# Stage one of a hybrid convolution and expert layer, cut in two over all tokens, with weights stored as one run a partition

## The chip, the cores and the metric

The kernel runs on eight cores of one Trainium2 chip. Each core computes one prompt of 2048 tokens and 16 of the 128 sample sequences (4 tokens each): 2112 tokens in all, with no exchange between cores. Every core holds its own copy of all weights in HBM. The time is the device time of the slowest core, in microseconds (us). Engines are named as in the profile: PE (matrix products; PEld its weight loads), DVE (vector), ACT (activations, by function tables that have to be loaded), POOL (GpSimd, which here mostly issues casting and indirect DMAs) and SP (which issues plain DMAs).

## The reference

```python
def _layer(x, c, buf_a, buf_b, ...):
    mod = silu(c) @ w_ada + b_ada                        # 6 x 1024 columns
    sh1, sc1, gt1, sh2, sc2, gt2 = split(mod)
    h = rmsnorm(x, norm1_g) * (1 + sc1) + sh1
    b_a, c_a, h_a, v_b, g_b, mg_a, mg_b = split(h @ w_in)     # 5 x 512, 2 x 1024 columns
    y_a = (b_a * causal_dwconv3(c_a * h_a)) @ w_out_a
    conv_b = causal_dwconv31(v_b * sigmoid(g_b))
    y_b = silu(layernorm(conv_b + bias)) @ w_out_b       # over 512 channels
    merged = sigmoid(mg_a) * y_a + sigmoid(mg_b) * y_b
    x = x + gt1 * (merged @ w_o)
    h2 = rmsnorm(x, norm2_g) * (1 + sc2) + sh2
    return x + gt2 * hier_moe(h2)     # 4 groups, best group, its best 2 of 4 SwiGLU experts (256 wide)
```

A final rmsnorm gives the outputs; the last inputs of both convolutions are outputs too. There is one layer. Weights and activations arrive as float32.

## The kernel before, in words

Tokens are worked on in five passes: four of 448 prompt tokens and a last one of 256 prompt and 64 sample tokens. Channels lie on partitions in eight chunks of 128. Weights are loaded by POOL in blocks of 256 columns (512 for w_out_a and w_out_b), 512 KB each as bf16, cast by the DMA; w_ada has 24 such blocks, w_in 18. A block of w_in, w_ada, w_o, w1 or w3 is read from HBM in 1024 runs of 1 KB.

Every engine runs its own list of instructions, written out in order by the functions `tensor`, `scalar`, `vector`, `gpsimd` and `sync`; they meet by semaphores. `on.wait_ge(signal, tag)` waits until the instruction with that tag is done, `landed(...)` is a DMA's semaphore. PSUM's eight banks are handed out in turn (`Ring`), and each is free again when the evacuation named with it is done.

*Start.* `load_mod` brings w_ada blocks 0 to 7 through four buffers (`ring4`, block hb waits for the product of block hb - 4); their products give shift and scale of the first norm. Ten blocks of w_in for stage one (`w1b`, order `W1ORD`) follow on the same queue.

*Stage one* (L388 by `proj`) takes pass after pass. In each, the list `S1` has 20 projections: gate and value of the long convolution (evacuated by ACT L731 and DVE L956 into `ub`), then what the short convolution needs (L736, L739, L969), then the short convolution on PE (L399 to L403) and its product `za` (L993). Between the projections stand the next pass's squares (ACT L688), their sum (PE L380), the root (L693, L695) and the modulated norm (DVE L936, then ACT L700 into `hT`), and in passes 1 and 2 eight more w_ada blocks each (L370, `ORDER1`). The gate blocks are asked for during and after the last passes.

*Long convolution.* After the last pass, SP moves `ub` into `uT` (48 DMAs, L1509 and L1511), which puts 16 groups of 32 channels and four phases on the partitions; PE then does nine products for each of the 16 groups (L458, L464) with weights that DVE builds (L948), and sums for the layer norm (L445, L446, L474). `uT` and `ring4` share addresses.

*Layer norm and remap.* DVE `z_norm` (L1031, L1033) and ACT `z_out` (swish, L773) run over the 16 groups, with the 16 gate projections of pass 0 and their sigmoids (L777) two groups apart between them. SP moves the result back by 16 DMAs (L1524, `remap_out`). Only then does POOL ask for `woa`, `wob` and `wo` (L1405 to L1408).

*Token passes.* For each pass: gates (pass 1 on), the two branch products (L563, L573), the merge on DVE (L1040 to L1046), w_o (L589), x2 (L1053) and its store to HBM (L1550). Beside pass i stand the second norm (L486, L782 to L794, L1072), router, ranks and slots of pass i - 1; the normalised rows go to HBM (`h2rows`), the slots by indirect DMA (L1422).

*Experts.* For 16 experts POOL gathers 416 rows each (L1445, two experts ahead), PE transposes them (L614) and does the three products (L626, L630, L643); results go to HBM (L1565). Weights (L1413 to L1415) have five sets of buffers: five experts ahead, each load behind the last product of the expert whose buffers it takes. *End.* The two results of each token are gathered (L1467), weighted and added (L666, L1338), normalised (L1353) and stored (L1581).

```python
def load_expert(ex):
    slot = ex % NWS
    done = landed("expert", slot)
    pool.dma_start(out=wA[slot][:], in_=w1_d[ex].rearrange("(kc p) f -> p kc f", p=128)).then_inc(*done.mark(ex))
...
for ex in range(NE):
    if ex + 2 < NE:
        load_slots(ex + 2)
    if ex + NWS < NE:
        on.wait_ge(mm, ("y", ex, 3, 1))
        load_expert(ex + NWS)
```

Of the kernel before, what the change touches and what calls it, by code (L numbers as in the profile page):

```python
# [16 lines left out]
D = 1024  # L17
# [88 lines left out]
def program(known):  # L106
# [20 lines left out]
    w_ada_d = din("w_ada", [D, 6 * D])  # L127
    w_in_d = din("w_in", [D, D_IN])
    w_oa_d = din("w_out_a", [512, D])
    w_ob_d = din("w_out_b", [512, D])  # L130
    w_o_d = din("w_o", [D, D])
    wr_d = din("wr", [128, NDC * 32])
    w1_d = din("w1", [NE, D, DE])
    w3_d = din("w3", [NE, D, DE])
    w2_d = din("w2", [NE, DE, D])
# [10 lines left out]
    x2_d = nc.dram_tensor("x2s", [128, NDC, NT], F32).ap()  # L146

    w_ada_v = w_ada_d.rearrange("(kc p) n -> p kc n", p=128)
    w_in_v = w_in_d.rearrange("(kc p) n -> p kc n", p=128)
    w_oa_v = w_oa_d.rearrange("(kc p) n -> p kc n", p=128)  # L150
    w_ob_v = w_ob_d.rearrange("(kc p) n -> p kc n", p=128)
    w_o_v = w_o_d.rearrange("(kc p) n -> p kc n", p=128)
    xT_dv = xT_d.rearrange("p (c t) -> p c t", c=NDC)
    yT_dv = yT_d.rearrange("p (c t) -> p c t", c=NDC)

    es = ExitStack()
    with es:
# [44 lines left out]
        gbig = al("gbig", [128, NDC, 64], F32)  # L202
        gtmp = gbig[:, 0, :]
# [5 lines left out]
        aD = take(40960)  # L209
        aE = take(30720)  # L210
        aF = take(14336)
# [4 lines left out]
        w1b = [al("w1b%d" % i, [128, NDC, 256], BF16, off=aD + 4096 * i) for i in range(10)]  # L216
        xs1 = [al("xs0", [128, NDC, PW], F32, off=aF), al("xs1", [128, NDC, PW], F32, off=aE)]
        ring4 = [al("ring%d" % i, [128, NDC, 256], BF16, off=aE + 14336 + 4096 * i) for i in range(4)]
        tmp = al("tmp", [128, 2, PW], F32)
        aG = cur["o"] - 3584  # L220
        rstd = al("rstd", [128, PW], F32)
        ca = al("ca", [128, 2, PW], F32)
        sg = al("sg", [128, 2, PW], F32)
        ua = al("ua", [128, 4, 4, 113], BF16)
        uas = al("uas", [128, 4, 4, 32], BF16)
        ba = al("ba", [128, 4, PW], BF16)
        dga = al("dga", [128, 12, 128], BF16)
        nap_t = al("nap_t", [128, 4, 2], F32)
        nbp_t = al("nbp_t", [128, 4, 4, 8], F32)
        nas_t = al("nas_t", [128, 4, 2, NSEQ_S], F32)  # L230
        nbs_t = al("nbs_t", [128, 4, 4, NSEQ_S], F32)
        aGe = cur["o"]
# [1654 lines left out]
```

## Time and profile before

| | us |
|---|---|
| median of 3 runs (1099.88 to 1129.01) | 1112.18 |
| profiled execution | 1111.43 |
| its span on the slowest core (core 2) | 1109.9 |
| spans of the eight cores | 1081.5 to 1109.9 |
| PE busy in that span | 749.6 (68%) |
| DVE, ACT, POOL busy | 447.6, 370.6, 237.3 |
| read from HBM, written | 153.74 MB, 36.42 MB |

All rows are of core 2, the slowest. Busy PE time counts pipelined products and is no measure of PE at its peak; idle time of an engine costs something only where another waits for it. The bytes of a DMA queue, and the GB/s of a stretch, are those delivered: a casting weight load reads twice as many from HBM.

### The profile page before, as it was taken

Reading aid. Unit: us, or ns where it says so; the run is one execution under the profiler, and the core shown is the slowest. Engines: PE = TensorE matmul, PEld = TensorE weight load, DVE = VectorE, ACT = ScalarE, POOL = GpSimd, SP = SyncE. Lnnn points to the kernel's source line nnn. Section 1 sums busy time; section 2 is a strip of 40 time slices with the busy share of each in tenths; the row PEclk is TensorE's granted clock in tenths of the full one; section 3 lists DMA queues with packets and bytes.
Section 4 is the critical chain, followed back from the end, with each engine's and each line's share of the span. In section 5 each row is a group of like instructions: output and inputs, shape, how many; then the busy total and the mean of one; then the engine's idle time right before and its main releaser. Section 6 shows DMA issues by size and latency. Waiting matters only on the chain.

```text
span 1109.9 us, 14570 instructions; the slowest of 8 cores (1081.5 to 1109.9 us)
## 1 busy us (share of the span) xinstructions
PE 749.6 (68%) x4982; PEld 427.1 (38%) x4982; DVE 447.6 (40%) x1040; ACT 370.6 (33%) x586; POOL 237.3 (21%) x253
## 2 busy tenths in 40 slices
PE   1159679999973489999998573196448547792542
PEld 0025345566431134544455242053225324451531
DVE  1023032265571246555653555142224224441546
ACT  2044444533489005362625233021112112220312
POOL 1400211101000200202023040544224225204630
PEclk9569898999996689999999785598779679796656
DMA  9997959637102970241509939359998999854586
GB/s 205 149 173 114 150 97 130 83 64 95 21 21 49 187 173 2 39 128 25 143 18 113 188 38 160 81 105 213 218 201 138 167 157 186 166 172 130 157 259 227
DMA packets 143345, 142.69 MB, mean 129 GB/s; under 512 B 16898, under 2 KB 129410, under 8 KB 141602
## 3 DMA queue, kind: packets, MB, share of 16 engines
q0 software_dynamic: 100224, 74.29, 47.1%
q1 hardware_dynamic: 43042, 67.40, 21.5%
q8 instruction: 43, 0.70, 0.3%
q14 instruction: 36, 0.29, 0.1%
HBM read 153.74 MB, written 36.42 MB: 171 GB/s over the span
## 4 chain that ended last, share of the span: by engine, by line
PE 43%; DMA 28%; DVE 8%; issue 7%; ACT 5%; POOL 4%; another core or an unknown queue 2%; SPq 1%; DVEq 0%; ACTq 0%; POOLq 0%
PE ps_all L388 19%; DMA xsb<-h2rows,idt 12%; DMA ring<-w_ada 7%; PE ps_all L643 4%; PE ps_all L458 3%; PE ps_all L589 3%; DMA x2s<-xb 2%; PE ps_all L563 2%; PE ps_all L614 2%; POOL xsb L1445 2%; PE ps_all L573 2%; DMA h2rows<-hrow 2%; PE ps_all L626 2%; PE ps_all L630 2%
## 5 line engine op out<-in xcount | busy, mean ns | idle before, releaser
L388 PE MATMUL ps_all<-hT,w1b 128*128 128x448 bf16 (+1 forms) x800 | 156.2, 356 | 8.7 <-ACT hT L700 8.7
L388 PE MATMUL ps_all<-hT,wg 128*128 128x448 bf16 (+1 forms) x640 | 126.1, 352 | 25.9 <-ACT sg L777 13.3
L614 PE MATMUL ps_all<-identB,xsb 104*128 104x104 bf16 x512 | 40.1, 247 | 112.3 <-DMA xsb<-h2rows,idt 103.3
L388 PEld LDWEIGHTS ps_all<-hT,w1b 128*128 128x128 bf16 x800 | 79.5, 101 | 76.3 <-issue 17.4
L1422 POOL DMA_INDIRECT slotid<-tok,six x38 | 36.6, 964 | 282.2 <-DVE six L1194 241.4
L388 PEld LDWEIGHTS ps_all<-hT,wg 128*128 128x128 bf16 x640 | 62.8, 100 | 80.9 <-issue 32.3
L873 ACT ACTIVATE yrow<-ps_all 104x512 bf16<-104x512 f32 x64 | 38.0, 597 | 165.7 <-PE ps_all L643 165.6
L614 PEld LDWEIGHTS ps_all<-identB,xsb 104*128 104x128 bf16 x512 | 34.3, 118 | 120.2 <-issue 118.1
L1445 POOL DMA_INDIRECT xsb<-h2rows,idt x64 | 70.4, 1100 | 46.6 <-issue 18.3
L1300 DVE COPY hE<-ps_all 128x832 bf16<-128x832 bf16 x64 | 36.5, 588 | 104.4 <-PE ps_all L614 101.7
L589 PE MATMUL ps_all<-merged,wo 128*128 128x448 bf16 (+1 forms) x320 | 65.4, 364 | 14.7 <-issue 8.4
L777 ACT ACTIVATE sig<-ps_all 128x448 bf16<-128x448 f32 (+1 forms) x64 | 32.2, 511 | 109.5 <-PE ps_all L388 107.3
L643 PE MATMUL ps_all<-wC,aT 128*104 128x512 bf16 x256 | 65.3, 410 | 1.1 <-DVE aT L1307 0.8
L563 PE MATMUL ps_all<-za,woa 128*128 128x448 bf16 (+1 forms) x160 | 37.2, 357 | 25.8 <-DMA woa<-w_out_a 25.8
L626 PE MATMUL ps_all<-hE,wA 128*128 128x416 bf16 x256 | 51.6, 346 | 1.6 <-DVE hE L1300 1.6
L666 PE MATMUL ps_all<-dgA,gat 112*128 112x112 bf16 x224 | 23.2, 284 | 42.7 <-DMA gat<-yslots,six 26.7
L1467 POOL DMA_INDIRECT gat<-yslots,six x38 | 39.8, 1048 | 55.9 <-DMA yslots<-yrow 37.8
L630 PE MATMUL ps_all<-hE,wB 128*128 128x416 bf16 x256 | 51.5, 345 | 0.0
L1322 DVE CAST yrow<-ps_all 104x512 bf16<-104x512 f32 x64 | 43.9, 690 | 18.5 <-PE ps_all L643 17.8
L589 PEld LDWEIGHTS ps_all<-merged,wo 128*128 128x128 bf16 x320 | 32.1, 103 | 46.1 <-issue 23.7
L370 PE MATMUL ps_all<-scT,ring 128*128 128x17 bf16 x384 | 13.5, 173 | 52.8 <-DMA ring<-w_ada 52.8
L1307 DVE TENSOR_TENSOR aT<-ps_all,slb 128x416 bf16<-128x416 f32 x32 | 18.9, 592 | 73.2 <-PE ps_all L630 71.0
(214 smaller groups left out, 1204.5 us busy)
## 6 DMA issues: line engine op xcount, KB each, us to landing
yslots<-yrow SPq DMA_DIRECT2D x16, 832.0 KB
ring<-w_ada POOLq DMA_DIRECT2D x24, 512.0 KB, 14.8
wA<-w POOLq DMA_DIRECT2D x16, 512.0 KB, 17.2
wB<-w POOLq DMA_DIRECT2D x16, 512.0 KB, 20.4
wC<-w POOLq DMA_DIRECT2D x16, 512.0 KB, 26.3
xs<-xT SPq DMA_DIRECT2D x4, 1792.0 KB, 14.9
xb<-xT SPq DMA_DIRECT2D x4, 1792.0 KB, 11.4
x2s<-xb SPq DMA_DIRECT2D x8, 896.0 KB, 13.2
```

Source lines behind the costliest of these rows:

```text
L388: x = pe.matmul(PS(b, P.n), wt[:, kc, j * 128:(j + 1) * 128], hT[P.idx][:, kc, :], start=(kc == 0), stop=(kc == NDC - 1))
L563: x = pe.matmul(PS(ba_, P.n), woa[m // 4][:, kc, j * 128:(j + 1) * 128], za[i][:, kc, :], start=(kc == 0), stop=(kc == 3))
L589: x = pe.matmul(PS(b, P.n), wo[m // 2][:, kc, (m % 2) * 128:(m % 2 + 1) * 128], merged[:, kc, 0:P.n], start=(kc == 0), stop=(kc == NDC - 1))
L614: x = pe.transpose(pv[:, j * CAP + t * TP:j * CAP + (t + 1) * TP], xsb[s][:, t, (2 * q + j) * 128:(2 * q + j + 1) * 128], identB[0:TP, 0:TP])
L626: x = pe.matmul(PS(b1, CAP), wA[slot][:, kc, f * 128:(f + 1) * 128], hE[s][:, kc, :], start=(kc == 0), stop=(kc == NDC - 1))
L630: x = pe.matmul(PS(b3, CAP), wB[slot][:, kc, f * 128:(f + 1) * 128], hE[s][:, kc, :], start=(kc == 0), stop=(kc == NDC - 1))
L643: x = pe.matmul(ps_all[0:TP, b, :], aT[s][:, f, t * TP:(t + 1) * TP], wC[slot][:, f, h * 512:(h + 1) * 512], start=(f == 0), stop=(f == 1))
L873: act.activation(out=yrow[ex % 2][:, t, 0:512], in_=ps_all[0:TP, ring.bank["y", ex, t, 0], :], func=AF.Copy).then_inc(*ad.mark(("y", ex, t)))
L1322: dve.tensor_copy(yrow[ex % 2][:, t, 512:1024], ps_all[0:TP, ring.bank["y", ex, t, 1], :]).then_inc(*vd.mark(("y", ex, t)))
L1422: pool.indirect_dma_start(out=idt_d[:, :], out_offset=bass.IndirectOffsetOnAxis(ap=six[k][0:rows, gt:gt + 1], axis=0), in_=tok[0:rows, gt: ...
L1445: pool.indirect_dma_start(out=xsb[ex % 2][:, t, :], out_offset=None, in_=rows_d[:, :], in_offset=bass.IndirectOffsetOnAxis(ap=idt[0:TP, ex ...
L1467: pool.indirect_dma_start(out=gat[i % 2][0:rows, ti, k, :], out_offset=None, in_=ys_d[:, :], in_offset=bass.IndirectOffsetOnAxis(ap=six[k] ...
```

## The change

Host side: every weight block is stored contiguously, so that each partition reads one run of 8 KB (`_blocks`); x, x2 and y are stored by pass, so that each partition has one run of 14 KB (10 KB in the last pass) (`_by_pass`, `tokens`).

Order: stage one is cut into `S1B` (gate and value of the long convolution) and `S1A` (the rest, in a new function `short`). All five passes do `S1B` first; pass 0 then does `short`, the long convolution follows, and `short` of passes 1 to 4 comes after it, with `z_norm` and `z_out` (`ZN`) and the w_ada blocks 8 to 23 (`MODS`) between its projections. The gates of pass 0 stand in its token pass as in the others. The first norm's squares are shared between ACT and DVE, the sample tokens' norm is three wide operations (`apply1s`) in place of 24 narrow ones, x has three buffers, and root and norm of the next pass are placed anew (`NORM`). The first eight w_ada blocks have eight buffers (`early` shares the addresses of `w1b` 0 to 3). In pass 0 a projection waits for each chunk of `hT` on its own. x of pass 1 is asked for once block 5 has landed. Before it asks for the first experts, POOL now waits for the x2 store of pass 3. Most SBUF addresses are dealt out anew; the arithmetic of the other stages is as it was.

```diff
+        early = [al("early%d" % i, [128, NDC, 256], BF16, off=aA + 4096 * i) for i in range(4)]
...
+        S1B = [m for c in range(4) for m in (16 + c, 12 + c)]
+        S1A = [m for c in range(4) for m in (4 + c, 8 + c)] + [0, 1, 2, 3]
+        NORM = {(0, 0): [("sq", 1, 0), ("sq", 1, 4)], (0, 1): [("sq", 1, 2), ("sq", 1, 6)], (0, 3): [("ss", 1, 0)],
+                (1, 0): [("sq", 2, a) for a in (0, 4, 2, 6)], (1, 1): [("ss", 2, 0)], (1, 5): [("sq", 3, 0), ("sq", 3, 4)], (1, 6): [("sq", 3, 2), ("sq", 3, 6)], (1, 7): [("ss", 3, 0)],
+                (2, 2): [("sq", 4, 0), ("sq", 4, 4)], (2, 4): [("sq", 4, 2), ("sq", 4, 6)], (2, 6): [("ss", 4, 0)]}
...
+        MODS = dict([((1, 5 + 2 * k), 8 + k) for k in range(4)] + [((2, 1 + 2 * k), 12 + k) for k in range(6)] + [((3, 1 + 2 * k), 18 + k) for k in range(6)])
+        LNF = [4 * c + g for g in range(4) for c in range(4)]
+        ZN = dict([((1, 2 + k), LNF[k]) for k in range(10)] + [((2, k), LNF[10 + k]) for k in range(6)])
...
                 for kc in range(NDC):
+                    if P.idx == 0:
+                        on.wait_ge(ad, ("h", 0, kc))
                     x = pe.matmul(PS(b, P.n), wt[:, kc, j * 128:(j + 1) * 128], hT[P.idx][:, kc, :], start=(kc == 0), stop=(kc == NDC - 1))
...
+            def short(P):
+
+                i = P.idx
+                for k, m in enumerate(S1A):
+                    on.wait_ge(landed("w1", m // 2), 0)
...
+                    if (i, k) in MODS:
+                        mod(MODS[i, k])
...
+            short(PASSES[0])
...
             ring.n[ALL_BANKS] = 2
+            for P in PASSES[1:]:
+                short(P)
...
+                for m in range(NDC):
                     for half in range(2):
-                        for m in range(NDC):
-                            on.wait_ge(landed("wg", 4 * half + m // 2), 0)
-                            proj(P, ("gate", i, half, m), wg[4 * half + m // 2], m % 2, (ad, ("gate", i, half, m)))
...
+            def sq1(P, a):
+                on.wait_ge(landed("x1", P.idx), 0)
+                x_ = xin[P.idx % 3][:, a:a + 2, 0:P.n]
+                dve.tensor_tensor(hT[P.idx][:, a:a + 2, :], x_, x_, ALU.mult).then_inc(*vd.mark(("sq", P.idx, a)))
...
+            halo(PASSES[0])
+            on.wait_ge(mm, ("cvbs", 15))
+            for hb in range(8, 12):
+                load_mod(hb)
+            load_gate(7)
+            on.wait_ge(vd, ("wt", 15))
+            load_gate(5)
+            on.wait_ge(mm, ("lns", 1))
+            for k in (2, 3, 4):
                 load_gate(k)
-
+            for hb in range(12, 16):
+                load_mod(hb)
+            halo(PASSES[1])
+            for hb in range(16, 22):
+                load_mod(hb)
+            halo(PASSES[2])
+            on.wait_ge(vd, ("ln_b", 15))
+            load_gate(6)
             for g in range(4):
                 on.wait_ge(landed("remap_out", g), 0)
-            on.wait_ge(ad, ("zb", 15))
+            for hb in range(22, 24):
+                load_mod(hb)
+            for i in range(4):
+                pool.dma_start(out=flat(wo[i]), in_=w_o_d[i]).then_inc(*landed("wo", i).mark(0))
             for i in range(2):
...
+                on.wait_ge(mm, ("mod", 20 + 2 * i))
+                pool.dma_start(out=flat(woa[i]), in_=w_oa_d[i]).then_inc(*landed("woa", i).mark(0))
+                on.wait_ge(mm, ("mod", 21 + 2 * i))
+                pool.dma_start(out=flat(wob[i]), in_=w_ob_d[i]).then_inc(*landed("wob", i).mark(0))
+            halo(PASSES[3])
...
-                pool.dma_start(out=wA[slot][:], in_=w1_d[ex].rearrange("(kc p) f -> p kc f", p=128)).then_inc(*done.mark(ex))
...
+                pool.dma_start(out=flat(wA[slot]), in_=w1_d[ex]).then_inc(*done.mark(ex))
...
                     on.wait_ge(mm, ("gate", 3, 1, 7))
+                    for h in range(2):
+                        on.wait_ge(landed("x2st", 3, h), 0)
                     load_expert(0)
...
+            on.wait_ge(landed("early", 1), 5)
             load_x1(PASSES[1])
-            sp.dma_start(out=wr_sb[:].rearrange("p a b -> p (a b)"), in_=wr_d[:, :]).then_inc(*landed("wr").mark(0))
+            on.wait_ge(landed("w1", 6), 0)
+            load_x1(PASSES[2])
+            load_x1(PASSES[3])
...
+def _blocks(w, n):
+
+    k, m = w.shape
+    return np.ascontiguousarray(w.reshape(k // 128, 128, m // n, n).transpose(2, 1, 0, 3).reshape(m // n, 128, -1))
```

## Rows read from the trace of the kernel before

**Rows 1.** Stages: stretch, its length, busy us (x instructions) of each engine, granted clock, DMA share, GB/s.

```profile
70.50:263.70 193.20, 176.37 (x1209) 99.33 (x1210) 65.25 (x150) 82.45 (x157) 19.68 (x26) 0.92 0.76 109
263.70:304.50 40.80, 40.80 (x317) 20.30 (x318) 21.61 (x27) 19.76 (x30) 3.72 (x4) 1.00 0.48 62
304.50:396.70 92.20, 45.41 (x234) 20.37 (x230) 39.18 (x67) 52.96 (x62) 6.49 (x8) 0.77 0.52 89
396.70:590.70 194.00, 181.30 (x1040) 93.71 (x1041) 106.96 (x278) 79.71 (x120) 29.60 (x32) 0.98 0.29 71
716.90:1003.00 286.10, 194.22 (x1280) 117.86 (x1280) 104.68 (x198) 55.81 (x97) 92.32 (x92) 0.83 0.89 170
```

**Rows 2.** Chain of waits that ended last: start, us, what (columns x PE instructions).

```profile
43.95 17.15 DMA ring<-w_ada
...
217.16 19.67 PE ps_all L388 x104
239.17 21.73 PE ps_all L388 x160
...
597.80 26.51 DMA x2s<-xb
```

**Rows 3.** Groups of ACT instructions up to 410 us: count, busy us, mean ns, idle before.

```profile
L777 ACT ACT_TABLE_LOAD x11 | 14.1, 1283 | 0.2
```

**Rows 4.** PE in order of time: start, us, instructions, idle before them and releaser.

```profile
70.49 13.28 PE L388 MATMUL ps_all<-hT,w1b 128*128 128x448 bf16 x56 [8.67 <-ACT hT L700]
...
126.80 0.55 PE L370 MATMUL ps_all<-scT,ring 128*128 128x17 bf16 x16
127.21 3.19 PE L388 MATMUL ps_all<-hT,w1b 128*128 128x448 bf16 x16
...
307.11 0.95 PE L474 MATMUL ps_all<-vss,blk 128*128 128x16 bf16 x32 [0.44 <-ACT vss L760]
...
375.54 1.65 PE L563 MATMUL ps_all<-za,woa 128*128 128x448 bf16 x4 [25.85 <-DMA woa<-w_out_a]
...
396.74 3.52 PE L589 MATMUL ps_all<-merged,wo 128*128 128x448 bf16 x9 [4.87 <-DVE merged L1046]
...
622.35 2.29 PE L388 MATMUL ps_all<-hT,wg 128*128 128x320 bf16 x8 [12.59 <-ACT sig L777]
```

**Rows 5.** Waits over the span: us in total, times, longest.

```profile
PE ps_all L614 <- DMA xsb<-h2rows,idt: 103.3, 8, 24.0
```

**Rows 6.** DMA queues, 40 to 60 us: packets, MB, share of 16 engines.

```profile
q0 software_dynamic: 5710, 2.88, 124.3%
```

**Rows 7.** Stretches again (columns of rows 1).

```profile
1.00:60.00 59.00, 7.01 (x120) 4.72 (x120) 3.44 (x24) 10.44 (x23) 19.37 (x23) 0.69 1.11 178
380.00:394.00 14.00, 11.87 (x57) 5.68 (x55) 11.49 (x20) 0.00 (x0) 0.00 (x0) 0.92 1.30 169
757.00:950.00 193.00, 111.78 (x734) 68.98 (x735) 61.96 (x127) 30.69 (x54) 63.10 (x63) 0.79 1.02 178
```

**Rows 8.** DMA queues, 406 to 418 us, where only SP's copies run.

```profile
q1 hardware_dynamic: 1056, 1.84, 41.4%
```

**Rows 9.** DVE in order of time, first norm of pass 0.

```profile
64.83 1.28 DVE L936 SCALAR_TENSOR_TENSOR tmp<-xs,gsc,rstd 128x448 f32<-128x448 f32 x2 [0.27 <-ACT hT L700]
```

**Rows 10.** Tile uT: SP's issues, ns min/median/max, first and last start.

```profile
L1509 SPq DMA_DIRECT2D uT<-ub x32: 586/602/1600, 219.5 to 270.0; - x32
```

**Rows 11.** PE in order of time: last products of experts 1, 11, 12 and 13.

```profile
743.71 1.89 PE L643 MATMUL ps_all<-wC,aT 128*104 128x512 bf16 x8
...
951.88 5.49 PE L643 MATMUL ps_all<-wC,aT 128*104 128x512 bf16 x16
965.52 3.62 PE L643 MATMUL ps_all<-wC,aT 128*104 128x512 bf16 x16
976.97 3.62 PE L643 MATMUL ps_all<-wC,aT 128*104 128x512 bf16 x16
```

**Rows 12.** Chain of waits at the end (columns of rows 2).

```profile
1061.86 13.34 DMA x2b<-x2s
```

More of the change, by code:

```diff
@@ L223, in program @@
[L223 to L232, printed above, removed]
-        gH = [take(4096) for _ in range(3)]
@@ L234, in program @@
[L234 to L236 removed]
+        w1b = [al("w1b%d" % i, [128, NDC, 256], BF16, off=aA + 4096 * i if i < 6 else aZ + 4096 * (i - 6)) for i in range(10)]
+        xin = [al("xs%d" % i, [128, NDC, PW], F32, off=o_) for i, o_ in enumerate((aV, aV + 14336, aW))]
+        cT = al("cT_sb", [128, NDC, NQ], F32, off=aV + 28672)
+        zid = al("zid", [128, NE * 4], U32, off=aV + 29248)
@@ new lines, in program @@
+        ring4 = [al("ring%d" % i, [128, NDC, 256], BF16, off=aT + 4096 * i) for i in range(4)]
+        early = [al("early%d" % i, [128, NDC, 256], BF16, off=aA + 4096 * i) for i in range(4)]
+        tmp = al("tmp", [128, 2, PW], F32, off=aS)
+        rstd0 = al("rstd0", [128, PW], F32, off=aS + 3584)
+        sg = al("sg", [128, 2, PW], F32, off=aS + 5376)
+        rstd12 = al("rstd12", [128, 2, PW], F32, off=aS + 8960)
+        ca = al("ca", [128, 2, PW], F32, off=aS + 8960)
+        g1big = al("g1big", [128, NDC, 64], F32, off=aS + 12544)
@@ new lines, in program @@
+        woa = [al("woa%d" % i, [128, 4, 512], BF16, off=aT + 8192 * i) for i in range(2)]
+        wob = [al("wob%d" % i, [128, 4, 512], BF16, off=aT + 8192 * i + 4096) for i in range(2)]
+        wo = [al("wo%d" % i, [128, NDC, 256], BF16, off=aV + 14336 + 4096 * i) for i in range(4)]
+        xb = [al("xb0", [128, NDC, PW], F32, off=aA), al("xb1", [128, NDC, PW], F32, off=aV)]
+        merged = al("merged", [128, NDC, PW], BF16, off=aA + 14336)
+        hrow = [al("hrow%d" % i, [128, 1024], BF16, off=o_) for i, o_ in enumerate((aA + 21504, aV + 30720))]
@@ L404, in conv_a @@
                 ring.empty[b] = emptied
+            for hb in range(4):
+                mod(hb)
             norm1_sum(PASSES[0])
-            for hb in range(8):
+            for hb in range(4, 8):
                 mod(hb)
@@ L1021, in vector @@
             after()
-            for k in ("nap", "nbp", "nas", "nbs"):
-                on.wait_ge(landed("out", k), 0)
+            for P in PASSES[1:]:
+                short(P)
+            mk_gsc(gsc2, 4, V_N2G, "gsc2")
             dve.memset(rt["L"][:], 0.0)
@@ L1394, in gpsimd @@
-            on.wait_ge(mm, ("pr", LAST, 19))
-            load_gate(3)
-            on.wait_ge(mm, ("cvs", 3))
-            on.wait_ge(vd, ("zas", 3))
-            for k in range(4, 8):
-                load_gate(k)
+            on.wait_ge(mm, ("mod", 3))
+            pool.memset(uT[:, :, 0:8], 0.0).then_inc(*gd.mark("uT_zero"))
+            pool.dma_start(out=uT[:, :, 520:648], in_=sh_d.rearrange("p (g k) -> p g k", g=16)).then_inc(*landed("sh").mark(0))
+            load_gate(0)
+            load_gate(1)
```

448 lines of the change are left out of this document (226 added, 222 removed).

## The prediction

> **What bounds the kernel now.** I read the table of stages first, then the chain of waits, then PE's order of time at each gap, then the DMA queues. The table shows that TensorE is the bound in some stages only [rows 1]: in the long convolution (263.7 to 304.5) and in the token passes (396.7 to 590.7) PE is busy nearly all the time at a granted clock of 1.00 and 0.98, but between 304.5 and 396.7 it is busy for 45.4 of 92.2 us, and in the expert stage for 194 of 286. These gaps are where time can come from; the 194 us of passes are not.
>
> The chain names what ends each gap. At the start it is the loads of w_ada, the last of eight landing at 43.95 + 17.15 = 61.1 [rows 2]; inside stage one PE waits for w_ada again where a pass turns to blocks that were only just asked for. After the convolution it is ScalarE: the gate's sigmoid and the layer norm's swish alternate, and the sigmoid line alone reloads its table eleven times at 1.28 us [rows 3], and its partner reloads in between. Only then does the remap run, and only after the remap are the merge's weights asked for: PE waits 25.9 us for woa and starts wo at 396.7 [rows 4]. In the expert stage PE waits 103 us for the gathered rows, in eight waits [rows 5].
>
> How fast DMA goes decides three of the terms. From 40 to 60 us there are weight loads alone: 5710 packets deliver 2.88 MB of bf16, so 5.76 MB of float32 are read at 288 GB/s, and a packet (512 B delivered, 1 KB read) holds an engine 20 x 16 x 1.243 / 5710 = 70 ns [rows 6]. From 380 to 394, nearly all of it wo in the same runs, it is 169 GB/s delivered, 338 read [rows 7]. SyncE's 1792 B copies, alone from 406 to 418, cost 12 x 16 x 0.414 / 1056 = 75 ns each [rows 8]: almost the same time for 1.7 times the bytes. That is the ground for expecting something from longer runs.
>
> **The change part by part.** All against the profiled execution, 1111.43 us, 0.75 under the median of 1112.18.
>
> *Stage one to the first wo.* Built up from zero, to set against 396.7.
>
> (a) Start: from 1 to 60 us 178 GB/s deliver 10.5 MB [rows 7]; by their shapes 5.2 of it are two x loads, the sample history and constants, so 5.3 are weights, 10.6 read, 15.8 MB in all. The new order needs eight blocks (8.4), x of pass 0 (1.8), constants (0.3) and about half of x of pass 1 (0.9), which is held back until block 5 lands: 11.4 / 15.8 x 59 = 43 us. From there to the first matmul the old gap is 70.5 - 61.1 = 9.4 [rows 2, 4], and waiting per chunk instead of for all eight saves about 1.3: 51 us (44 to 58).
>
> (b) Part one for all tokens: a projection is 19.67 / 13 = 1.51 us, one of the last pass 21.73 / 20 = 1.09 [rows 2]. Eight plus the norm's sum make 13.6 a pass, 4 x 13.6 + 8.7 = 63. New is that the next norm must fit into eight projections instead of twenty. After its sum come a table load and two activations, then eight steps that pass from DVE to ACT, two in 1.28 + 0.27 [rows 9], so 6.2 for eight: some 9 to 12 us in all, of which 7.5 lie beside the last five projections. I take 4.5 uncovered in each of four passes: 81. Bounds are all covered, 63, and none, 63 + 4 x 12 = 111. The squares that move to DVE appear in no row; at two 448-wide products of 0.64 they are an estimated 1.3 each [rows 9], beside a DVE that is idle for two thirds of this stage [rows 1].
>
> (c) Part two of pass 0 covers the remap into uT: 12 x 1.51 plus the short convolution, 239.17 - 236.83 = 2.3 [rows 2]: 20.5. If that cover were gone, SyncE's 48 issues of 0.6 [rows 10], 29 us, would stand there.
>
> (d) Convolution and sums as now, 263.7 to 308: 44.3 [rows 4].
>
> (e) Part two of the other passes: 3 x 20.5, 15 for the last, and 16 w_ada blocks, each of which holds PE from 126.80 to 127.21 [rows 4]: 83. Beside them lie layer norm, swish (one table load now) and the remap out; DVE has 16 x 2 x 0.75 (0.64 stretched to 528 columns) = 24 for the norm in two passes of 20 us, so it fits, and 16 issues of 0.6 for the remap end some 40 us before its first reader; uncovered, this is today's gap.
>
> (f) But these 83 us must also cover the loads. ring4 lies under uT, so GpSimd asks for w_ada 8 to 23, six gate blocks, wo, woa and wob only from the convolution's end on: 30 blocks, 31.5 MB, and 2.7 for x and the history on SyncE. PE first needs the last of them half way through the first gates, 3 + 83 + 18 = 104 us later. At 300 GB/s 34.2 MB take 114 and about 2 to land: 12 late, most of it at w_ada 12 to 17, queued behind five gate blocks. At 338 it is nothing, at the 251 of the expert stage (below) 34. The halo copies queued behind these loads on GpSimd come after products that PE passes earlier anyway.
>
> (g) Gates with the branches, 16 x 1.51 + 16 x 0.76, and the last merge, 4.9 [rows 4]: 41.2. Sum: 51 + 81 + 20.5 + 44.3 + 83 + 12 + 41.2 = 333, a gain of 64 (20 to 100, from the bounds of (a), (b) and (f)).
>
> *Store before the experts.* x2 of pass 3 shares DMA with nine expert blocks and takes 26.5 us; PE idles 12.6 there [rows 2, 4]. The new wait on GpSimd lets the store go first, with 3.1 MB ahead of those blocks: 11 us at 288. Gain 13 (0 to 15). The experts' blocks then start later; they have 80 us.
>
> *Experts.* Ten experts, 743.7 to 951.9, take 20.8 each; with weights resident one takes 976.97 - 965.52 = 11.45 [rows 11]. Each moves 3.15 MB of weights, 0.85 of gathered rows and 0.85 of results; with two x2 loads 52 MB in 208 us, 251 GB/s at a DMA share of 1.02 [rows 7]. No row shows an 8 KB run into 4 KB. Below: nothing gained, or a loss (last rival). Above: the resident pace, 94 us. Between 251 and the best stretch of 338 I take 300, on the upper side because packets cost by count more than by size [rows 6, 8]: 174 us, gain 34.
>
> The Trainium skill (HBM Reference, Specifications (TRN2)) puts a core's share of HBM at about 358 GB/s when both cores of a pair stream. As an estimate from that page 52 MB would take 146 us and the gain would be 62.
>
> *End.* x2 loads and y stores in one run a partition: one x2 load on the chain takes 13.3 us for 1.8 MB [rows 12]; at 200 GB/s it would take 9. Gain 4 (0 to 10).
>
> Sum: 64 + 13 + 34 + 4 = 115, so 1111 - 115 = **996 us**.
>
> **Rivals.** *Run length buys nothing.* For it: the 338 GB/s above were read in 1 KB runs, and the expert stage may be slow because gathers and stores to HBM are mixed in. Against it: 70 ns against 75 [rows 6, 8]. Then experts and end give nothing, and (f) is 16 late: 1111 - 60 - 13 = 1038. The Trainium skill (DMA: Bandwidth & Descriptors, Specifications) speaks for this rival: it has line rate from 512 B a transfer on, and the old runs satisfy that.
>
> *Weights run as in the best stretch.* At 338 the experts take 154 us (54 gained), the start is some 6 shorter, the lag 5: 77 + 13 + 54 + 6 = 150, 961 us. Against it: all eight cores would have to hold that rate with stores between.
>
> *The saving turns into new waits.* Part one uncovered (111 instead of 81), loads at 251 (22 more late), runs worth nothing: 64 - 52 + 13 = 25, so 1086, within 2%. Against it: DVE and ACT are half idle in this stage [rows 1].
>
> *Slower.* Long packets hold up the gather: the rows of the next expert but one wait behind three blocks on the same GpSimd queue, and already eight such waits make 103 us [rows 5]. If each gather had to sit out all three blocks on top of today's time, 1.57 MB delivered at 144 GB/s are 10.9 us an expert: 10 x 10.9 = 109 lost, 1111 - 77 + 109 = 1143. It decides from 28.5 us an expert on.
>
> **How the numbers follow.** A measurement of this kernel can tell about 2% from no change, so that is the bound used. Chances: forecast (965 to 1025) 0.58, runs worth nothing 0.19, best stretch 0.13, new waits 0.06, slower 0.04. The first three are faster: 0.90, 0.06, 0.04. The range 942 to 1052 takes in the forecast, the run-length rival and most of the best stretch, and leaves out the other two.
>
> **What would show it.** First projection near 51 us; convolution ending near 195; PE waiting for w_ada about 12 us in part two of pass 2; wo of pass 0 near 333; no alternating table loads; no PE wait at x2 of pass 3; about 17 us an expert while weights load. The forecast is wrong if part one takes over 95 us, if experts stay at 20 us or more, or if the packets of a weight block do not fall from 1024 to 128.

## The result and the profile after

The changed kernel takes **1048.76 us** (median of four executions, 1043.64 to 1057.0), the kernel before in the same series 1120.60. The ratio is 0.949 with an interval of 0.934 to 0.964: faster, by 72 us instead of the 115 forecast. That ratio times the 1112.18 us from which the forecast started is 1055, just above the upper end of its range of 942 to 1052, in which 1048.76 itself lies. A second series gave 1052.32 and a ratio of 0.944 (0.937 to 0.952). Executions in which part of the chip ran disturbed are left out of every ratio, though not of the medians; where too few were left for a ratio, I give stage lengths instead, and for one kernel those of six cores.

The profiled execution took 1045.57 us; its slowest core is core 6, span 1043.5. The stage table of that core answers to [rows 1] (columns as there): the stretches are part one with part two of pass 0, the convolution, the rest of stage one, the token passes to the last wo, the experts.

```profile
45.60:152.40 106.80, 92.56 (x468) 47.58 (x470) 51.48 (x90) 56.45 (x89) 3.18 (x6) 0.94 0.64 127
152.40:196.40 44.00, 42.32 (x346) 21.38 (x352) 23.24 (x34) 22.47 (x36) 2.93 (x6) 1.00 0.04 5
196.40:336.50 140.10, 125.45 (x934) 71.14 (x931) 58.19 (x112) 48.33 (x101) 14.09 (x29) 0.94 0.83 162
336.50:591.60 255.10, 233.88 (x1345) 123.80 (x1346) 137.06 (x367) 102.85 (x158) 31.47 (x37) 0.95 0.43 77
666.10:945.40 279.30, 192.81 (x1280) 118.32 (x1280) 104.10 (x197) 55.82 (x97) 82.07 (x91) 0.83 0.81 173
```

Between the convolution and wo, where PE was busy for half of the time [rows 1], it is now busy for 125 of 140 us. The expert stage looks as before: 193 of 279 us, a DMA share of 0.81, 173 GB/s.

PE in order of time, the places that answer to [rows 4] (start, us, instructions, idle before them and releaser): the first projection, the wait inside part one, two waits for w_ada, the first wo, and wo of the last pass.

```profile
45.64 8.64 PE L409 MATMUL ps_all<-hT,w1b 128*128 128x448 bf16 x32 [5.20 <-ACT hT L736]
...
66.39 4.87 PE L409 MATMUL ps_all<-hT,w1b 128*128 128x448 bf16 x16 [3.92 <-ACT hT L736]
...
229.78 0.58 PE L388 MATMUL ps_all<-scT,ring 128*128 128x17 bf16 x16 [6.49 <-DMA ring<-w_ada]
...
274.58 0.58 PE L388 MATMUL ps_all<-scT,ring 128*128 128x17 bf16 x16 [5.88 <-DMA ring<-w_ada]
...
336.52 1.67 PE L624 MATMUL ps_all<-merged,wo 128*128 128x448 bf16 x8 [1.61 <-DVE merged L1113]
...
608.05 2.29 PE L624 MATMUL ps_all<-merged,wo 128*128 128x320 bf16 x8 [9.79 <-ACT hrow L856]
```

The 25.9 us for woa are gone. The chain of waits (start, us, what) shows what stands in the token passes now: x2 stores in passes 1 to 3, and a store of the rows that the experts gather, behind the first experts' blocks.

```profile
402.55 23.39 DMA x2s<-xb
...
467.91 26.20 DMA x2s<-xb
...
543.17 16.77 DMA x2s<-xb
...
592.56 16.80 DMA h2rows<-hrow
```

And in the expert stage the wait that answers to [rows 5] is nearly what it was (103.3 before), while the packets have fallen: below it is the GpSimd queue (packets, MB, share of 16 engines), first of the kernel before on core 2 from 757 to 950 us, then of this one from 692 to 887.

```profile
PE ps_all L649 <- DMA xsb<-h2rows,idt: 99.4, 8, 23.3
...
q0 software_dynamic: 25715, 22.86, 83.0%
...
q0 software_dynamic: 7518, 24.25, 71.9%
```

Stage by stage, median of the eight cores from PE's order of time, in us (all 8 cores of the profiled execution of each kernel):

| stretch | before | after | forecast gain | measured gain |
|---|---|---|---|---|
| start to first wo | 390.5 | 339.9 | 64 | 51 |
| first wo to first gathered rows (token passes) | 320.6 | 318.6 | 13 | 2 |
| expert stage | 278.5 | 270.8 | 34 | 8 |
| end | 94.5 | 90.0 | 4 | 4.5 |

Between the two slowest cores (2 before, 6 after) the same four are 60.2, -9.4, 6.0 and 9.7, in all 66.5 of the 66.4 us between their spans. So two terms of the forecast missed, the experts and the store before them. The first came near its number, but the experiments show that it did so in part for another reason than the forecast had.

### The profile page after: what moved, and what is told of

Its sections match the earlier page's. It is cut to its first block, busy times and chain, and to the rows that moved or that the text cites. A ratio compares the mean times of both kernels' runs of the same rounds, so it can differ in the third digit from the quotient of the medians.

```text
span 1043.5 us, 14536 instructions; the slowest of 8 cores (1019.9 to 1043.5 us)
## 1 busy us (share of the span) xinstructions
PE 754.4 (72%) x4975; PEld 430.8 (41%) x4982; DVE 456.6 (44%) x1029; ACT 338.7 (32%) x557; POOL 206.4 (20%) x253
## 4 chain that ended last, share of the span: by engine, by line
PE 41%; DMA 34%; DVE 9%; issue 6%; POOL 5%; ACT 3%; DVEq 0%; SPq 0%; another core or an unknown queue 0%; ACTq 0%; POOLq 0%
PE ps_all L409 17%; DMA xsb<-h2rows,idt 14%; DMA x2s<-xb 6%; PE ps_all L678 4%; DMA ring<-w_ada 4%; DMA early<-w_ada 3%; DMA h2rows<-hrow 3%; PE ps_all L494 3%; POOL xsb L1522 2%; PE ps_all L649 2%; DVE xb L1139 2%; PE ps_all L624 2%; PE ps_all L608 2%; PE ps_all L598 2%; PE ps_all L701 1%
## 5 line engine op out<-in xcount | busy, mean ns | idle before, releaser
L409 PE MATMUL ps_all<-hT,w1b 128*128 128x448 bf16 (+1 forms) x800 | 159.4, 360 | 15.4 <-ACT hT L736 11.4
L828 ACT ACTIVATE sig<-ps_all 128x448 bf16<-128x448 f32 (+1 forms) x80 | 40.9, 518 | 110.0 <-PE ps_all L409 98.3
L624 PE MATMUL ps_all<-merged,wo 128*128 128x448 bf16 (+1 forms) x320 | 60.5, 350 | 13.8 <-ACT hrow L856 12.2
L1107 DVE TENSOR_TENSOR mtmp<-ps_all,sig 128x448 f32<-128x448 f32 (+1 forms) x40 | 23.8, 596 | 54.7 <-PE ps_all L598 49.4
L678 PEld LDWEIGHTS ps_all<-wC,aT 128*104 128x104 bf16 x256 | 34.2, 139 | 25.0 <-issue 7.4
```

The lines of the kernel that those rows point to most:

```text
L409: x = pe.matmul(PS(b, P.n), wt[:, kc, j * 128:(j + 1) * 128], hT[P.idx][:, kc, :], start=(kc == 0), stop=(kc == NDC - 1))
L624: x = pe.matmul(PS(b, P.n), wo[m // 2][:, kc, (m % 2) * 128:(m % 2 + 1) * 128], merged[:, kc, 0:P.n], start=(kc == 0), stop=(kc == NDC - 1))
L678: x = pe.matmul(ps_all[0:TP, b, :], aT_[s][:, f, t * TP:(t + 1) * TP], wC[slot][:, f, h * 512:(h + 1) * 512], start=(f == 0), stop=(f == 1))
L828: act.activation(out=dst, in_=PS(ring.bank["gate", P.idx, half, m], P.n), func=AF.Sigmoid).then_inc(*ad.mark(("gate", P.idx, half, m)))
```

## The experiments

**Order and runs apart.** Four kernels: the kernel before with the new layout alone, the changed kernel with the old layout, and the changed kernel with only one group of arrays in old runs.

```diff
# e1: the kernel before, each weight block one run; x, x2, y by pass
-  w_ada_d = din("w_ada", [D, 6 * D])
+  w_ada_d = din("w_ada", [24, 128, 2048])
# e2: the changed kernel, all of this undone
# e3: the changed kernel, only x, x2 and y as before
-  return ap[:, NDC * P.t0 + h0 * P.n:NDC * P.t0 + h1 * P.n].rearrange("p (c t) -> p c t", t=P.n)
+  return ap.rearrange("p (c t) -> p c t", c=NDC)[:, h0:h1, P.t0:P.t0 + P.n]
# e4: the changed kernel, only w1, w3, w2 as before
-  pool.dma_start(out=flat(wA[slot]), in_=w1_d[ex])
+  pool.dma_start(out=wA[slot][:], in_=w1_d[ex].rearrange("(kc p) f -> p kc f", p=128))
```

> The kernel before with nothing changed but the layout in HBM: weights in one 8 KB run a partition, x, x2 and y by pass. Theory A (the order of stage one gave nearly the whole gain, the runs give a little in the expert stage, 278 to 270.8 us in the medians of eight cores, a little at the end, 94.5 to 90, and some 5 us at the start): 8 + 4 + 5 = 17 us, ratio 0.985. Theory B (the long runs of x and x2 cost something in the token passes and eat that up; in the changed kernel an x2 store takes 18.9 us in the median instead of 13.2): within 5 us of the kernel before, ratio 0.995 to 1.005, and the passes (first wo to first gathered rows on PE, 320.6) at 325 to 335. Theory C (the loads of stage one gain as well, those of w_ada and of woa, which PE waits 26 us for): 35 us or more, ratio 0.97 or less.

> The changed kernel with every array in HBM laid out as before. Theory A: loses the 17 us of the runs, ratio 0.965 (from 0.949), first wo at some 345 instead of 339.9. Theory B: as fast as the changed kernel or a little faster, ratio 0.94 to 0.955, the passes at 310 to 316 instead of 318.6. Theory C: ratio 0.98 or more, first wo at 360 or later, because 30 blocks asked for from the convolution's end on land later.

> The changed kernel with x, x2 and y laid out as before (1792 B runs), weights in long runs. Theory A (the kind of run of x and x2 does not matter in the passes): 4 us lost at the end, ratio 0.953. Theory B (runs of 7 and 14 KB are slower a byte than 1792 B runs, so that x2 stores land late and PE waits for them): the x2 store's median back near 13 us, passes at 308 to 312, ratio 0.940 or less.

> The changed kernel with w1, w3 and w2 of the experts in runs as before (1 KB, 1 KB, 4 KB), all else changed. If the 8 us of the expert stage came from the long runs: experts at 278 instead of 270.8, ratio 0.956. If they came from something else (the order of loads, the buffers): experts at 271, ratio 0.949. If the long runs hold up the gathered rows: experts below 266, ratio 0.944 or less.

Measured (medians of eight cores; an expert is the mean from the last products of expert 1 to those of expert 11, as in [rows 11]):

| kernel | time, ratio (interval) | first projection | first wo | passes | experts | an expert |
|---|---|---|---|---|---|---|
| before | 1111 to 1121 | 68.5 | 390.5 | 320.6 | 278.5 | 19.9 |
| layout alone | 1088.7, 0.982 (0.973 to 0.991) | 58.0 | 369.3 | 325.3 | 267.4 | 18.8 |
| order alone | 1089.6, 0.983 (0.973 to 0.993) | 57.7 | 367.1 | 318.9 | 281.9 | 20.5 |
| both (the change) | 1048.8, 0.949 (0.934 to 0.964) | 46.4 | 339.9 | 318.6 | 270.8 | 19.1 |
| both, x short | 1065.4 profiled, no ratio | 57.5 | 356.4 | 315.3 | 273.9 | 19.2 |
| both, experts short | 1057.3, 0.951 (0.942 to 0.961) | 46.6 | 337.3 | 316.8 | 283.0 | 20.6 |

Each half alone brings 1.7 to 1.8%, both bring 5.1%. Up to the first wo they bring 21 and 23 us alone and 51 together: the new order needs 30 blocks late, and in old runs they come later, as theory C had it for the order alone (367 against 360 or later): on core 6 PE waits 29.7 us for w_ada with the order alone and 13.1 with both. So most of the 51 is not the order's: 23 are, and the runs add 27 on top of it. The layout alone is held back by its even cores, whose spans are 1077.6 to 1086.2 us where the odd ones take 1039.6 to 1051.0; most of that lies in pass 3 (below). In the expert stage the runs are worth 11 to 12 us in both pairs that differ in them alone (278.5 to 267.4, 283.0 to 270.8), not 34; and the order gives 3 us of it back.

Theory B, that long runs of x and x2 slow the passes, falls: short ones give 3 us there, within the scatter of the cores (306 to 321 and 308 to 330). The layout alone did take 325.3 there, as B had it, but by pass 3 of the even cores alone; which of its long runs makes that pass worse than before, no run separates. Short runs of x and x2 cost 17 us ahead of the passes instead, 11 of them before the first projection, which no theory had. The DMA issues of core 6 from 0 to 40 us (x of passes 0 and 1; tile, engine, count, KB, median us to landing) show where, first the changed kernel, then the one with short x:

```profile
xs<-xT SPq DMA_DIRECT2D x2, 1792.0 KB, 12.1
```

```profile
xs<-xT SPq DMA_DIRECT2D x2, 1792.0 KB, 34.3
```

The same x beside the same weight blocks takes 34.3 us in 1792 B runs and 12.1 in one run a partition. The two queues take turns by packet, so the one with shorter packets gets fewer bytes. These are their packets, MB and share in the kernel with short x from 10 to 20 us, when both have work:

```profile
q0 software_dynamic: 319, 1.16, 70.4%
q1 hardware_dynamic: 318, 0.57, 27.9%
```

In the kernel before the counts of that stretch on core 6 are as equal, 1305 and 1311, with short packets in both queues.

**A core without its neighbour.** The layout alone showed a pattern: from wo of pass 3 to wo of pass 4 the even cores took 85 to 91 us and the odd ones 60 to 66. The kernel before has it too, less strongly: cores 1, 2, 5 and 6, one of each pair, took 70 to 78 and the others 59 to 63. So the next kernels ran on one core, and on two.

```diff
-  res = run_bass_kernel_spmd(nc, in_maps, core_ids=list(range(NCORES)))
+  res = run_bass_kernel_spmd(nc, in_maps[:1], core_ids=list(range(1)))
```

> The changed kernel launched on one core; the seven other batches are left out (their outputs are copies of the first). All that changes for the core is that nobody shares HBM with it. Theory P (the expert stage and the stores of the passes are held to what the cores draw from HBM together): the expert stage falls from 270.8 us (median of eight cores) to 235 or less, 16 to 17.5 us an expert while weights load instead of 19.6, and the first projection comes before 42 us instead of 46.4. Theory Q (the core's own DMA engines and queues set the pace, a packet costs what it costs): the stage stays at 262 to 279 and the start at 45 to 47.

> The same on two neighbouring cores, 0 and 1; the six other batches are left out. If theory P holds and it is the pair that shares: the expert stage as on eight cores, 265 to 279. If P holds and the share is that of all eight: as on one core. Under theory Q: 262 to 279 in all three.

> The kernel before on one core; the seven other batches are left out. If sharing HBM holds up stage one, the passes and the experts in this kernel as it does in the changed one: first projection at 50 to 60 instead of 68.5, wo of pass 3 to wo of pass 4 at 62 or less, the expert stage at 230 to 245 instead of 278.5, in all 1000 to 1030 us, and the gain of the change alone on a core (against 927.5) is 75 to 100 us, more than the some 65 on eight cores. If the old runs are what held it (packets on the core's own engines): expert stage 260 or more, in all over 1050.

> The changed kernel with the experts' weights in short runs (1 KB, 1 KB, 4 KB), launched on one core; the seven other batches are left out. Alone and with long runs the expert stage takes 226.4 us. If short runs cost time on the core's own DMA engines, whether or not HBM is shared: 238 us or more. If the length of the runs only matters where two cores draw on the same HBM: 224 to 230.

| kernel, cores | time | first projection | first wo | passes | experts | an expert |
|---|---|---|---|---|---|---|
| changed, 8 | 1048.8 | 46.4 | 339.9 | 318.6 | 270.8 | 19.1 |
| changed, 2 | 1029.9 | 47.4, 46.9 | 342.0, 334.9 | 313.4, 311.3 | 273.5, 268.1 | 19.8, 18.3 |
| changed, 1 | 927.5 | 37.0 | 317.0 | 285.5 | 226.4 | 14.6 |
| changed, experts short, 1 | 946.1 | 37.1 | 317.9 | 289.8 | 236.0 | 15.7 |
| before, 1 | 987.3 | 50.9 | 360.1 | 286.1 | 239.4 | 15.9 |

Theory P holds, and it is the pair: one neighbour costs 102 us, the six other cores some 20 more (the kernels on one and two cores ran once each). Alone an expert takes even less than the 16 to 17.5 us expected. Here are the stretches from expert 1 to expert 11, first of the changed kernel alone, then of core 0 beside core 1, then of core 6 of eight:

```profile
629.00:775.00 146.00, 116.43 (x804) 70.97 (x802) 67.08 (x137) 34.24 (x60) 61.33 (x71) 0.91 0.99 250
```

```profile
681.00:879.00 198.00, 120.76 (x803) 74.77 (x801) 67.69 (x137) 34.23 (x60) 61.28 (x71) 0.81 0.94 188
```

```profile
692.00:887.00 195.00, 120.73 (x797) 74.69 (x795) 67.42 (x136) 34.23 (x60) 61.27 (x71) 0.81 0.92 188
```

The last two columns matter: DMA share and GB/s. The DMA engines are busy for 92 to 99% of each row, but deliver 250 GB/s alone and 188 with a neighbour. So a packet takes longer beside a neighbour, and its engine counts as busy meanwhile. A share near 1 does not say that the engine's own work is the limit, and the time of a packet is not its price. In the terms of the forecast (52 MB for ten experts and two x2 loads) it is 356 GB/s alone, 266 with the neighbour.

That alone does not explain the miss, though. Without a neighbour the change is worth 987.3 - 927.5 = 60 us, less than on eight cores, where I expected 75 to 100; the kernel before alone is 13 us under the lowest that I expected. By stages it is 43, 1, 13 and 3: the expert stage gains 13 us alone too. And short runs against long ones cost 1.1 us an expert alone (15.7 against 14.6), 1.5 in company; the stage, 236.0, lies between the two expectations. The GpSimd queue in that stretch, short runs first (640 to 790 us), long ones second (629 to 775):

```profile
q0 software_dynamic: 25089, 22.89, 85.1%
```

```profile
q0 software_dynamic: 7516, 24.24, 75.0%
```

The packets fall to three tenths, the time that they hold the engines falls by 0.851 x 150 / (0.750 x 146) = 1.17 (1.23 for the bytes that each stretch moved). Packets do not cost by count.

**What the expert stage waits for.** Weights of experts 5 to 15 are not loaded.

```diff
-                if ex + NWS < NE:
-                    on.wait_ge(mm, ("y", ex, 3, 1))
-                    load_expert(ex + NWS)
```

> The changed kernel on eight cores, with no weights loaded for experts 5 to 15 (they reuse those of experts 0 to 4, so their results are other ones); gathers and stores stay. If what DMA moves sets the pace of the stage: experts at 11.5 to 13 us each instead of 19.6, the stage at 200 to 215. If the latency of the chain from a freed buffer over the gather to the next expert sets it: 16 us or more an expert.

The stage falls to 194 to 201 us, an expert to 12.0 (median), a shade under the forecast of the theory for the stage. So without these loads the chain of gathers costs next to nothing beyond the resident 11.45 [rows 11]; what lies between 12.0 and 19.1 is the moving of the weights.

**The new wait for the x2 store.** Taken out on eight cores, and on one.

```diff
-                    for h in range(2):
-                        on.wait_ge(landed("x2st", 3, h), 0)
                     load_expert(0)
```

> The changed kernel without the new wait of GpSimd for the x2 store of pass 3 ahead of the first experts' blocks. If the wait did what I forecast and its price is the later gather: wo of pass 3 to wo of pass 4 goes back from 54 to 63 us to 63 to 90 on at least half of the cores, and wo of pass 4 to the first gathered rows falls from 73.5 (median) to some 67; the slowest core loses 5 to 20 us, ratio 0.955 to 0.965. If the wait only moves DMA work from one place to another: both intervals change by the same amount, ratio 0.949. If it costs more than it brings: ratio below 0.945.

> The changed kernel without GpSimd's wait for the x2 store of pass 3, launched on one core; the seven other batches are left out. On eight cores one core of each pair took 87 to 88 us from wo of pass 3 to wo of pass 4 and the other 59 to 64. If it is the neighbour that takes the bandwidth: 53 to 62 us alone. If nine weight blocks ahead of the store are enough on the core's own queues: 75 or more.

Intervals from one wo to the next (the last one to the first gathered rows), us:

| kernel | pass 0 | pass 1 | pass 2 | pass 3 | pass 4 |
|---|---|---|---|---|---|
| before, median | 60.0 | 62.4 | 62.1 | 66.6 (59 to 78) | 67.5 |
| changed, median | 57.3 | 64.1 | 61.6 | 58.7 (54 to 63) | 73.6 |
| changed, no wait, cores 1, 3, 4, 6 | 57.3 | 60 to 69 | 57 to 60 | 87 to 88 | 63 to 66 |
| changed, no wait, cores 0, 2, 5, 7 | 57.3 | 62 to 63 | 61 to 64 | 59 to 64 | 64 to 70 |
| changed, no wait, one core | 57.3 | 57.1 | 57.5 | 53.1 | 58.6 |

Without the wait one core of every pair loses some 26 us in pass 3 and its neighbour does not. Core 4, DVE in order of time, then its chain:

```profile
577.83 1.28 DVE L1139 SCALAR_TENSOR_TENSOR xb<-xb,gsc,rb 128x448 f32<-128x448 f32 x2 [28.55 <-DMA x2s<-xb]
```

```profile
535.60 42.14 DMA x2s<-xb
```

On its neighbour, core 5, the x2 store on the chain takes 22.17 us, and alone the loss is absent (53.1): it is the neighbour. The wait takes it away, 87 to 59 on the losing cores, and its price is in pass 4: 73.6 with it, 65.3 (median) without. The kernel without it took 1056.0 us in its profiled execution, core 4 the slowest at 1054.1, against 1045.6; too few executions for a ratio. On one core the wait only costs: 915.7 us without it, 927.5 with it. There 9.5 of the 12 us lie in the expert stage (216.9 against 226.4), which on eight cores is as long either way (271.3 and 270.8).

**Moving bytes out of the crowded stretches.** If bytes in a crowd are the price, they should be asked for elsewhere: x of the next pass behind the x2 stores instead of ahead of them; the x2 loads of the expert stage after its last weights; expert 0's weights in pass 1, where hT of passes 0 and 1 is already free.

```diff
# e9, in SyncE's loop over passes: this moves behind the two x2 stores
-                    load_xr(PASSES[i + 1])
# e10
-                if ex == 2:
+                if ex == 11:
                     ...
                     load_x2(PASSES[0])
-                elif ex == 3:
+                elif ex == 12:
                     load_x2(PASSES[1])
-                elif ex == 12:
+                elif ex == 13:
# e11: both, and
+                if P.idx == 2:
+                    on.wait_ge(mm, ("gate", 1, 1, 7))
+                    for h in range(2):
+                        on.wait_ge(landed("x2st", 1, h), 0)
+                    load_expert(0)
```

> The changed kernel with one edit: in each token pass SyncE asks for x of the next pass behind the two stores of x2 instead of ahead of them. Theory S (in the passes the x load of 1.8 MB and the x2 stores meet, on a core whose neighbour does the same at the same time; alone a pass takes 57 us, with a neighbour 61 to 67 from the second pass on): passes two and three at 57 to 60 us instead of 61 to 67, 5 to 14 us gained, ratio 0.936 to 0.945. Rival R (what delays the stores is the neighbour's traffic, whichever order this core has): passes as before the edit, ratio 0.949. If x of the next pass then comes late: PE or DVE wait for x in the next pass, ratio above 0.955.

> The changed kernel with one edit: the three x2 loads of the expert stage are asked for after the stores of experts 11, 12 and 13 instead of 2, 3 and 12. If bytes set the pace while weights load (188 GB/s delivered, 3.6 MB of x2 among them): 3.67 / 0.188 = 19 us leave that stretch, of which some go into the last experts; gain 8 to 19 us, experts 252 to 263 instead of 270.8, ratio 0.932 to 0.942. If the chain of gathers sets it: experts at 268 to 273, ratio 0.949.

> Both edits, and the weights of expert 0 asked for in pass 1, as soon as x2 of that pass is stored, instead of behind the store of pass 3. If bytes through the pair's HBM are what these stretches wait for, the three add up: 5 to 14, 8 to 19, and 3.15 MB read less in the last pass and the expert stage, 8 to 12: ratio 0.91 to 0.93. If the passes are full already, the early block takes from pass 2 what it gives later: ratio 0.93 to 0.94.

> The changed kernel as it is, beside the next one on the same chip: ratio to the kernel before 0.94 to 0.955.

> The three edits together (x asked for behind the x2 stores, x2 loads late, expert 0's weights in pass 1). If they are worth what the separate runs let expect: 12 to 28 us under the changed kernel of the same series, ratio to the kernel before 0.92 to 0.935. If the difference came from comparing different series: within 8 us of it.

| kernel | time, ratio (interval) | passes | experts | an expert |
|---|---|---|---|---|
| x behind the stores | 1039.7, 0.930 (0.919 to 0.942) | 308.5 (cores 2 to 7) | 275.9 (cores 2 to 7) | 19.2 |
| x2 late | 1044.7, 0.932 (0.920 to 0.945) | 316.6 | 265.1 | 18.2 |
| all three | 1035.6, 0.926 (0.915 to 0.936) | 300.6 | 265.6 | 17.9 |
| changed, second series | 1052.3, 0.944 (0.937 to 0.952) | 318.4 | 273.4 | 19.2 |
| all three, second series | 1029.4, 0.922 (0.913 to 0.930) | 301.8 | 269.9 | 18.3 |

The ratios of the first three are from another series than that of the changed kernel and compare with it only roughly. In the one series that holds both, all three edits are 23 us under the changed kernel, and the intervals do not touch: this version is faster than both other kernels. Most of it is in the passes, 17 us. Pass 2 falls to 58 to 59 us, near the 57.5 of one core, but pass 1 stays at 57 to 68 on eight cores whichever order the loads have; why is open. x2 late gives 0.9 us an expert, 9 us over the ten that load weights, of which the stage keeps 5.7, under the 8 to 19 expected.

## Why the prediction was right or wrong

*Start to the first wo: the number right within its bounds, the reason only in part.* (a) First projection at 45.6 against 51. (b) and (c) together 106.8 against 101.5, with 13.5 us of stalls for the norm in four places against the 18 taken. (d) 44.0 against 44.3. (e) to (g) 140.1 against 136.2, with 13.1 us for w_ada against 12, though in two places and not mainly in pass 2. Sum 336.5 against 333 on the profiled core; in the medians the gain is 51, since there the kernel before comes to wo 6 us earlier than on its slowest core and the changed one 3 us later.

That (a) is 5 us early and (b) with (c) 5 us late, so that they cancel, is luck. And (a) was scaled from the rate of the old runs, with nothing taken for longer ones: in old runs the new order starts its projections at 57.7 and comes to wo at 367.1, 34 us behind the forecast, with 29.7 us of waits for w_ada on core 6, near the 34 that (f) gave for loads at 251 GB/s. The long runs make that up, 27 us. The sum gave them 4 in this stage, the difference between 16 and 12 us late in (f).

The table loads that alternated [rows 3] are gone, one left on the gate's line and one on that of the norm's swish:

```profile
L777 ACT ACT_TABLE_LOAD x1 | 1.3, 1283 | 0.8 <-DVE vT L1051 0.8
L828 ACT ACT_TABLE_LOAD x1 | 1.3, 1283 | 2.9 <-PE ps_all L409 2.9
```

*Store before the experts, 13 us: the mechanism was right, the net was not.* The wait brings 8 us in the median in pass 3 (66.6 to 58.7) and more on the cores that lost there. The step that failed is "The experts' blocks then start later; they have 80 us". What is late next is not the blocks but what queues behind them: the rows of pass 3 take 16.8 us to store at 592.56, PE waits 9.8 for hrow, and pass 4 grows by 6. From 560 to 690 us seven of the eight cores wait for hrow so, up to 14.7 us in all; without the new wait none does for more than 0.2. Besides, the forecast took one core of before, one of the losing ones, for all.

*Experts, 34 us: the step that failed is the rate, 300 GB/s for all 52 MB; measured are 266.* "Between 251 and the best stretch of 338 I take 300, on the upper side because packets cost by count more than by size [rows 6, 8]." The two rows differ in more than size. These are the same stretches on core 3, the neighbour of core 2, in the kernel before, 40 to 60 us first, then 406 to 418 us:

```profile
q0 software_dynamic: 5653, 2.85, 123.5%
```

```profile
q8 instruction: 1, 0.02, 0.7%
```

The 70 ns were measured beside a loading neighbour, the 75 ns beside an idle one. With no neighbour at all the weights' 1 KB runs take less, 20 x 16 x 1.45 / 7799 = 59.5 ns, as the queue from 25 to 45 us of the kernel before on one core shows:

```profile
q0 software_dynamic: 7799, 3.93, 145.0%
```

So without a loading neighbour a 1792 B packet takes a quarter longer than one of 1 KB. And that comparison counts shared time: a share over 100% means that packets of an engine overlap, and at 145.0% one ends every 20 x 16 / 7799 us, 41 ns. Against the 75 ns of the copies, which in their full stretches moved 382 GB/s (16 x 1792 B in 75 ns) and so did not overlap, the time goes with the bytes, 1.8 for 1.75.

For loads alone the 20% of the forecast (300 / 251) were nearly right all the same. From 20 to 30 us, with weight blocks streaming on both cores of a pair, core 6 of the changed order in old runs and of the changed kernel show:

```profile
q0 software_dynamic: 2857, 1.44, 123.4%
```

```profile
q0 software_dynamic: 467, 1.70, 102.6%
q1 hardware_dynamic: 61, 0.03, 1.3%
```

Twice the weights (float32 is read) and once the rest make 288 and 343 GB/s; over the eight cores it is 286 to 295 and 335 to 343. On one core it is 2 x 3.93 / 20 = 393 in 1 KB runs and 421 in 8 KB runs (below), 7% more. What fails is to give that gain to the whole stage. Only w1 and w3 were in 1 KB runs, 21 of the 52 MB. An estimate from the rows above: these 21 MB take 73 us at 288 GB/s and 61 at 343, and the difference of 12 is what the runs are worth in the stage (11 to 12). That this is the whole cause is not shown: on one core the same estimate gives 3 to 4 us, where short expert weights cost the stage 9.6.

The second fault is the upper end of that range: 338 GB/s was a stretch of pure loads, and the weight queue of the neighbour, core 3, had a share of only 37.3% in it. From 12 to 26 us the changed kernel streams weights on both cores, and here is core 6, then the same on one core:

```profile
q0 software_dynamic: 617, 2.24, 95.1%
q1 hardware_dynamic: 397, 0.17, 7.5%
```

```profile
q0 software_dynamic: 798, 2.89, 102.6%
q1 hardware_dynamic: 267, 0.12, 4.4%
```

Over 14 us these make 332 GB/s with the neighbour and 421 alone. The expert stage has 266 and 356, 20% and 15% less; it has gathers and stores among its loads, but no run here took those out, so what they cost stays an argument. The neighbour is measured as a reason why the stage runs at 266 and not at 356; the mix as the reason why it stays below pure loads is not.

The Trainium skill (HBM Reference, Specifications (TRN2)) says that the two cores of a domain share its bandwidth, that one alone measures about 425 GB/s and each of two streaming about 358, and that a number should say which it is. The trace comes near for pure loads, 421 and 332 to 343, and the expert stage stays well below, 356 and 266. The same section warns to try a change bound by DMA with both cores of the pair running; I used its 358 as an upper estimate and left the sharing out of the terms.

*End: right*, 4.5 us against 4 in the median.

*Rivals.* "Run length buys nothing" (1038) came nearest to 1048.8, but by luck: the new order in old runs, which is the kernel that it describes, took 1089.6. The runs are worth 11 to 12 us in the experts and 27 up to the first wo. Of its grounds the second is the one that the runs bear out: pure loads are no measure for the expert stage. The rule that it drew on, of the Trainium skill (DMA: Bandwidth & Descriptors, Specifications), line rate from 512 B on, is not what these loads show: 288 against 343 GB/s beside a neighbour, and 1.1 us an expert between short and long runs alone. "Slower", with gathers held up by long packets, is refuted by the short expert weights: they made the stage slower, not faster. "Best stretch" had the objection that decided it in its own text, that all eight cores would have to hold that rate with stores between. "New waits" has a slip: 1086 is 2.3% under 1111 and not within 2%; nothing else hung on it.

## What to carry to other kernels

A DMA rate read from a trace belongs to what the neighbouring core and the other queues did in that stretch: look at the neighbour's rows of the same microseconds before comparing two packet times, and take a stage's rate from the same mix of loads, gathers and stores. When a store is put ahead of a bulk load, follow the queue one step further and price what now stands behind the load. Before lengthening the runs of one queue, look at the packets of the queue that shares the engines with it. Moving transfers out of the crowded stretches brought 23 us here, longer runs in the most crowded one 12.

## What was not expected of the hardware

- One neighbour takes a quarter of a core's DMA rate (188 against 250 GB/s in the expert stage), the six other cores of the chip together cost 2% (1029.9 to 1048.8 us, one execution against the median of four).
- Two neighbours do not share evenly. Without the wait one of each pair stored x2 in 42.14 us on the chain where the other took 22.17, and which one loses differs between pairs (cores 1, 3, 4, 6). In the expert stage the even core is the slower one in all four pairs before (20.4 to 20.8 us an expert against 19.2 to 19.4) and after (19.1 to 20.4 against 18.4 to 19.2). This is a tendency and no rule: in the second series of the changed kernel the odd core is the slower one in two pairs (19.3 against 19.2, 19.8 against 19.2). As the time is that of the slowest core, taking the loss from one core was worth more than the mean shows.
- Two queues with work send as many packets as each other, 319 and 318 in 10 us, whatever their size. So short runs beside long ones on another queue suffer: the same x load took 34.3 us instead of 12.1.
